# The first RG-LRU segments in the same program order as the last chain of the delta rule

## What was changed

The RG-LRU tasks are put into the same list as the delta rule's, so that both share one block of the program on every engine. The first seven segments (`NL`) are spread over 81 list units (`TL`), from 25 units after the last projection slot. The gate products `gt` with `sl` and `gm` of a block are placed among the next block's segments, those of block 0 after the delta rule's end. `co`, `ce` and `s16c` of the state chain are placed 1.2 units later, and what follows them with them. Buffers are laid out anew, so that RG-LRU's first buffers take the place of those that the delta rule leaves early; `ended` makes a task wait for the last use of what it overwrites. PSUM banks of `x`, and of `cv` in the first seven segments, come from the two that the delta rule's wide products use in turn.

```diff
 # gdn_order
-                put(t + 1.4, "co", k, x, cc)
-                put(t + 1.9, "ce", k, x, cc)
-                put(t + 2.7, "s16c", k, x, cc)
+                put(t + 2.6, "co", k, x, cc)
+                put(t + 3.1, "ce", k, x, cc)
+                put(t + 3.9, "s16c", k, x, cc)
                 if cc == 1:
-                    put(t + 3.4, "os", k, x)
-                    put(t + 6.0, "orr", k, x)
-                    last = post(next_burst(t + 6.5) + 0.7, last, k, x)
+                    put(t + 4.6, "os", k, x)
+                    put(t + 6.9, "orr", k, x)
+                    last = post(next_burst(t + 7.2) + 0.7, last, k, x)
...
+    for t, task in lru_times(tp + 25.0):
+        put(t, "L", *task)
...
+NL, TL = 7, 81.0
+def lru_times(t0):
-    at = [23.0 * (i // 5) + 5.2 * (i % 5) for i in range(42)]
+    for i in range(47):
+        g, s = i // 5, i % 5
+        at.append(t0 + (TL / NL * i if i < NL else TL + 5.2 * (i - NL) if g < 2 else TL + 16.0 + (6.0 if g > 2 else 1.5 * s) + 23.0 * (g - 2) + 5.2 * s))
...
+        if g == 0:
+            t = t0 + TL + 2.6 * s + (0.8 if s == 4 else 0.0)
+        elif g < 7:
+            t = at[i + 5] - 4.0 if g > 1 else at[10] + 4.2 * s
+        else:
+            t = at[39] + 2.0 * s + (1.6 if s == 4 else 0.0)
+        put(t + 2.8 if s < 4 else t + 1.0, "gt", g, s)
+        put(t + 4.7 if s < 4 else t + 1.9, "sl", g, s)
+        put(t + 5.4 if s < 4 else t + 2.5, "gm", g, s)
...
-        put(t + 1.2, "wl", g + 2, 0)
+        put(t + 1.2, "wx", g + 2, 0)
+        put((t + 24.2 if 0 < g < 7 else t + 1.2 if g else t0 + TL + 16.0), "wg", g + 2, 0)
...
 # what an RG-LRU task waits for
+        ends = dict(proj=[done("conv", 19, 1, 2), done("ssum", 19), done("dec", 19, 0)], kq=[done("co", 17, 1, 1), done("tr", 18, 1)],
+                    inv=[done("uw", 19, 0), done("wc", 19, 0), done("ub", 19, 0)], odd=[done("ub", 18, 1), done("wc", 18, 1)],
+                    all=[done("go", 19, 0), (s0_out, 64 * 8), (pgs_out, 16 * 4)])
...
 # on each engine, here TensorE
                 for task in order:
+                    if task[0] == "L":
+                        if task in wide:
+                            free_bank(task)
+                        lru["pe"](e, q, task[1:])
+                        continue
```

More of the change, by code:

```diff
@@ L278, in dsig, with reuse, check_counts @@
         return Sig(name, self.st.enter_context(self.nc.semaphore(name)), 0)
-    def end_phase(self):
-        self.idle += [(s.sem, s.base + s.n) for s in self.live]
-        self.live = []
+    def reuse(self):
+        self.idle += [(s.sem, s.base + n) for s, n in self.live]
+    def check_counts(self):
+        for s, n in self.live + self.x_in:
+            assert s.n == n, s.name
     def sb(self, ph, name, shape, dt=F32):
@@ L310, in build @@
                 self.phase_gdn(ph, first)
[L311 to L318, removed]
-        return nc
[L321 to L350, removed]
+            self.check_counts()
+        return nc
     def io(self):
@@ L654, in phase_gdn @@
             nm = task[0]
-            if nm in first:
+            if nm in first or nm == "L":
+                if nm == "L" and (task[1] == "x" or task[1] == "cv" and 5 * task[2] + task[3] < NL):
+                    wides.append(task)
                 continue
@@ L675, in phase_gdn @@
                  (1, 2): self.winr[48], (1, 3): self.winr[56]}
[L677 to L681, removed]
+        s0 = sb(ph, "s0", [128, 16, 128])
+        kdm = [sb(ph, "kdm%d" % i, [128, 4, 128], BF16) for i in range(2)]
+        wq32 = sb(ph, "wq32", [128, 2, 16, 2, 8])
+        wsq = sb(ph, "wsq", [128, 2, 128])
+        vn, qs = sb(ph, "gvn", [128, 2, 128], BF16), sb(ph, "gqs", [128, 2, 128])
+        ot = [sb(ph, "got%d" % i, [128, 4, 128]) for i in range(3)]
+        on, junk = sb(ph, "gon", [128, 4, 128], BF16), sb(ph, "gjk", [128, 2, 128], BF16)
+        s32, s16 = sb(ph, "s32", [128, 2, 128]), sb(ph, "s16", [128, 2, 128], BF16)
         kdec = [sb(ph, "gkd%d" % i, [128, 4, 128], BF16) for i in range(4)]
@@ L701, in phase_gdn @@
         row = [sb(ph, "grow%d" % i, [6, 2, 512], BF16) for i in range(2)]
+        kq, vf = [None] * 3, [None] * 2
+        for i in (2, 0, 1):
+            kq[i] = sb(ph, "gkq%d" % i, [128, 4, 2, 2, 128], BF16)
+            if i == 2:
+                vf = [sb(ph, "gvf%d" % i, [128, 4, 2, 128], BF16) for i in range(2)]
         sums = sb(ph, "gsum", [128, 16])
@@ L846, in zcopy @@
                 S[task[0]].up(copy(z[:, 0:176].rearrange("p (s t) -> p s t", t=11)[:, :, 3:11], p3))
+        ends = dict(proj=[done("conv", 19, 1, 2), done("ssum", 19), done("dec", 19, 0)], kq=[done("co", 17, 1, 1), done("tr", 18, 1)],
+                    inv=[done("uw", 19, 0), done("wc", 19, 0), done("ub", 19, 0)], odd=[done("ub", 18, 1), done("wc", 18, 1)],
+                    all=[done("go", 19, 0), (s0_out, 64 * 8), (pgs_out, 16 * 4)])
+        ph.close()
+        self.lru_out = sb(self.st, "lru_out", [128, KC, TT], BF16)
+        with ExitStack() as later_ph:
+            lru = self.phase_lru(later_ph, order, ends, lambda *task: wide[("L",) + task] % 2)
+        self.reuse()
+        with ExitStack() as later_ph:
+            out = self.phase_out(later_ph, lru["done"])
         with nc.Block() as block:
@@ L880, in _ @@
                 q.wait_ge(pgs_out, 16 * 4)
+                out[4](e, q)
             @block.gpsimd
@@ L1429, in _, with phase_lru @@
                                         in_=self.bank(6, 0, 256).rearrange("p (s a t) -> p a s t", a=2, t=8)))
-    def phase_lru(self, ph):
+                out[2](e, q)
+    def phase_lru(self, ph, order, ends, wbank):
         sb, sig = self.sb, self.sig
-        order = lru_order()
+        order = [task[1:] for task in order if task[0] == "L"]
         V, W, w_in = self.vecs, self.W, self.w_in
@@ L1444, in phase_lru, with sgate, slots @@
             num[task] = num[task[0]]
+        ra, bb, sg = [None] * 3, [None] * 3, [[None, None], [None, None]]
+        def sgate(i, h):
+            return sb(ph, "lsg%d_%d" % (i, h), [128, 1024 + 128 * h])
+        def slots(which):
+            for i in which:
+                ra[i], bb[i] = (sb(ph, "l%s%d" % (n, i), [128, 1152]) for n in ("a", "b"))
+        mm = [sb(ph, "lm%d" % h, [128, 1024 + 128 * h]) for h in range(2)]
+        sg[1][1] = sgate(1, 1)
+        sb(ph, "lpad", [128, 384])
+        slots((1, 2))
         dg = [sb(ph, "ldg%d" % i, [128, 4, 128], F32R) for i in range(2)]
@@ L1449, in phase_lru, with ended, cbank, slot_ended @@
         tg = [sb(ph, "ltg%d" % i, [128, 512]) for i in range(2)]
[L1450 to L1454, removed]
+        slots((0,))
+        sg[0][0], sg[0][1], sg[1][0] = sgate(0, 0), sgate(0, 1), sgate(1, 0)
+        t16, hlast = sb(ph, "lt16", [128, 16]), sb(ph, "lhl", [128, 1])
+        dv, av, lv_ = sig("lru_dve"), sig("lru_act"), sig("lru_pool")
         def done(*task):
             return S[task[0]], num[task]
+        def ended(q, *groups):
+            for g in groups:
+                for sg_, n in ends[g]:
+                    q.wait_ge(sg_, n)
+        def cbank(g, s):
+            i = slot(g, s)
+            return wbank("cv", g, s) if i < NL else 2 + i % 2
+        def slot_ended(q, g, h):
+            ended(q, *(("proj", "kq") if (2 * g + h) % 3 == 0 else ("inv",)))
         def before(n, *task):
@@ L1682, in phase_lru, with pool @@
-        return pool, pe, act, dve, done
+        def pool(e, q, task):
+            nm, g, s = task
+            i2 = g % 2
+            if nm == "zi":
+                i = slot(g, s)
+                z = zb[i % 3]
+                ended(q, "proj")
+                q.wait_ge(S["cv"], i - 2)
+                if s == 0:
+                    S[nm].up(e.memset(z[:, 0:3].bitcast(F32), 0.0))
+                elif s < 4:
+                    q.wait_ge(*zc_done(i - 1))
+                    S[nm].up(e.tensor_copy(out=z[:, 0:3], in_=zb[(i - 1) % 3][:, 512:515]))
+                else:
+                    S[nm].up(e.tensor_copy(out=z3(z)[:, :, 0:3], in_=self.lcT[:, g, :].rearrange("p (s i) -> p s i", i=3)))
+            elif nm == "dl":
+                w4 = V[:, V_LCW:V_LCW + 32].rearrange("p (i b) -> p i b", b=8)[:, :, g:g + 1].broadcast_to([128, 4, 128])
+                ended(q, "proj")
+                if g >= 2:
+                    q.wait_ge(*done("cv", g - 2, 4))
+                S[nm].up(e.tensor_tensor(out=dg[i2][:], in0=self.idf[:].unsqueeze(1).broadcast_to([128, 4, 128]), in1=w4, op=ALU.mult))
+            elif nm == "wx":
+                q.wait_ge(*done("x", g - 2, 4))
+                self.load_w(e, 0, i2, self.winr[g] if g < 8 else (self.wbl_d[0], self.winr[49])[g - 8])
+            elif nm == "wg":
+                q.wait_ge(*done("gt", g - 2, 4))
+                self.load_w(e, 0, 2 + i2, self.winr[8 + g] if g < 8 else (self.wbg_d[0], self.winr[57])[g - 8])
+            elif nm == "a2":
+                h = s
+                ended(q, "all")
```

(141 more changed lines are left out.)

249 lines of the change are left out of this document (54 added, 195 removed).

## The computation

```python
u = rms_norm(x, norm_pre)
z = einsum('btd,de->bte', u, w_in)
lru_x, lru_gate, gdn_qkv, gdn_gate, gdn_b, gdn_a, m_lru, m_gdn = split(z)

# RG-LRU branch, 8 blocks of 128 channels
lru_xc = causal_depthwise_conv(lru_x, width 4) + lru_conv_b
r, ig = sigmoid(block_matmul(lru_xc, wa) + ba), sigmoid(block_matmul(lru_xc, wx) + bx)
a = exp(8 * r * log_sigmoid(a_logit))
h = scan(h = a * h + sqrt(1 - a * a) * ig * lru_xc)
lru_out = h * silu(lru_gate)

# gated delta rule, 8 heads, chunks with an inverse T of a triangular matrix
qkv = silu(causal_depthwise_conv(gdn_qkv, width 4))
v_new = u_i - w_i @ S                      # per chunk, in order
o_i = q_i @ S + a_i @ v_new
S = S * exp(g_last) + k_i.T @ v_new
gdn_out = rms_norm(o) * silu(gdn_gate)

merged = sigmoid(m_lru) * (lru_out @ w_br_lru) + sigmoid(m_gdn) * (gdn_out @ w_br_gdn)
y = x + rms_norm(merged @ w_out)
```

## Where the time went without the edit

| | us |
|---|---|
| median of 3 runs | 1481.61 (1476.55 to 1482.73) |
| the profiled execution's own time | 1481.19 |
| span of its slowest core (the 8 cores: 1469.5 to 1479.7) | 1479.7 |
| TensorE busy | 1236.6 (84%) |
| ScalarE busy | 814.2 (55%) |
| VectorE busy | 779.9 (53%) |
| last matmul of the delta rule's projections starts | 897.29 |
| last product of the delta rule starts | 966.02 |
| first product of RG-LRU starts | 970.28 |
| first product of the merge starts | 1166.93 |

### One profiled run, no edit

One profiled execution on the slowest core, in us unless ns is written; L12 is line 12 of the kernel. 1 busy time (PEld: TensorE's weight loads), 2 busy tenths in 40 slices (PEclk: granted clock), 3 DMA queues, 4 the chain that ended last, 5 costly groups with the idle time before them and its releaser, 6 DMA issues. The chain is left out here.

```text
span 1479.7 us, 29933 instructions; the slowest of 8 cores (1469.5 to 1479.7 us)
## 1 busy us (share of the span) xinstructions
PE 1236.6 (84%) x9102; PEld 765.3 (52%) x9102; DVE 779.9 (53%) x1544; ACT 814.2 (55%) x1810; POOL 605.5 (41%) x884
## 2 busy tenths in 40 slices
PE   4799877788877788877888876688888899999996
PEld 3555555555555465565565554544444345444542
DVE  6436666346756446757346657436767722222235
ACT  6456656446666546656446565159999711111165
POOL 4245463425444435454425442224545332222146
PEclk9999997889998999998889998589999999999999
DMA  7600023011013011013011022210101124311067
GB/s 214 124 2 2 2 29 60 6 58 30 2 23 66 6 58 30 3 23 66 6 58 31 2 51 37 61 44 15 29 15 29 30 43 86 58 29 29 18 234 257
DMA packets 46885, 72.80 MB, mean 49 GB/s; under 512 B 3924, under 2 KB 25660, under 8 KB 46556
## 3 DMA queue, kind: packets, MB, share of 16 engines
q1 hardware_dynamic: 34636, 47.26, 10.4%
q0 software_dynamic: 12096, 23.63, 10.1%
HBM read 75.35 MB, written 19.15 MB: 64 GB/s over the span
## 5 line engine op out<-in xcount | busy, mean ns | idle before, releaser
L1009 PE MATMUL ps<-s_xn,s_w 128*128 128x512 bf16 (+1 forms) x1280 | 277.4, 363 | 34.9 <-ACT s_gzb L1330 10.0
L1009 PEld LDWEIGHTS ps<-s_xn,s_w 128*128 128x128 bf16 x1280 | 114.8, 102 | 145.1 <-issue 60.2
L1234 DVE TENSOR_TENSOR s_gpy<-ps,s_gpy 128x512 bf16<-128x512 f32 (+1 forms) x200 | 133.9, 676 | 96.8 <-PE ps L1091 95.5
L1829 ACT ACTIVATE s_ms<-ps 128x512 f32<-128x512 f32 (+1 forms) x80 | 42.1, 534 | 186.4 <-PE ps L1791 173.5
L1024 PE MATMUL ps<-s_gzb,s_gdg 128*128 128x512 f32 (+1 forms) x480 | 135.5, 407 | 8.7 <-ACT s_gkq L1349 2.8
L1854 DVE SCALAR_TENSOR_TENSOR s_mt<-s_ms,ps 128x512 f32<-128x512 f32 (+1 forms) x80 | 48.3, 608 | 172.7 <-PE ps L1791 172.6
L1568 PE MATMUL ps<-s_xn,s_w 128*128 128x512 bf16 (+1 forms) x640 | 131.2, 352 | 4.0 <-PEq L848 3.9
L1791 PE MATMUL ps<-s_xn,s_w 128*128 128x512 bf16 (+1 forms) x640 | 125.1, 349 | 0.0
L1736 POOL TENSOR_TENSOR s_merged<-s_mt 128x512 bf16<-128x512 f32 (+1 forms) x40 | 44.1, 1104 | 172.4 <-DVE s_mt L1854 171.8
L926 POOL TENSOR_TENSOR s_gsq<-s_gkq 128x512 bf16<-128x512 bf16 (+1 forms) x80 | 72.9, 911 | 98.8 <-ACT s_gkq L1349 98.7
L1091 PE MATMUL ps<-s_gpy,s_gpt 128*128 128x128 bf16 x784 | 82.4, 231 | 34.9 <-ACT s_gpy L1385 20.6
(11 more groups left out here) (272 smaller groups left out, 2800.6 us busy)
## 6 DMA issues: line engine op xcount, KB each, us to landing
s_w<-winr POOLq DMA_DIRECT2D x64, 256.0 KB, 4.4
s_xt<-xp SPq DMA_DIRECT2D x16, 512.0 KB, 5.6
s_xn<-xp SPq DMA_DIRECT2D x16, 512.0 KB, 6.6
yp<-s_xn SPq DMA_DIRECT2D x16, 512.0 KB, 4.7
o_sgs<-s_s SPq DMA_DIRECT2D x28, 256.0 KB, 2.3
s_w<-wbl POOLq DMA_DIRECT2D x8, 256.0 KB, 5.4
s_w<-wbg POOLq DMA_DIRECT2D x8, 256.0 KB, 6.1
s_wout<-wout POOLq DMA_DIRECT2D x1, 2048.0 KB, 14.3
```

Of the source, the lines that this page charges most:

```text
L1009: i = e.matmul(self.bank(b, 0, c1 - c0), lhsT=W[hh][j][:, kk, :], rhs=self.xn[:, kk, c0:c1], start=(kk == 0), stop=(kk == KC - 1))
L1234: S[nm].up(e.tensor_tensor(out=py[x][lv % 2][:, 0:n, 1, :], in0=v3(self.bank(half(x, 0), 0, n * 128)), in1=py[x][(lv - 1) % 2][:, 0:n, 1, ...
```

## Timing with the edit

Change in run time: +0.67%.

| | before | after |
|---|---|---|
| median of 5 runs, us | 1479.30 | 1489.63 |
| ratio to the kernel before | 1 | 1.0067, 95% interval 1.0046 to 1.0087 |
| the profiled execution's own time, us | 1481.19 | 1488.76 |
| span of its slowest core, us | 1479.7 | 1487.2 |

The change makes the kernel 0.67% slower. Some runs of most kernels here, one of the five after the change among them (1581.52 us), show one die at a lower granted clock and take some per cent longer: medians are of all runs, ratios leave those out.

What follows compares the result with a forecast made beforehand. It took a chain of small dependent steps to bound the delta rule's end, and ScalarE to bound RG-LRU. Minus 25, plus 9, minus 4 and minus 2 gave minus 22 us: 1459.5 us, range 1443 to 1475.

Steps and rivals of the forecast that it cites:

- What bounds the kernel at the change: Delta rule's end: a chain of small dependent steps sets the time; RG-LRU: ScalarE bounds it, busy 135.84 of 145 us.
- The 31 idle microseconds swallow more than half; I charge 9 us.: Delta rule's tail: TensorE's idle time takes over half of the inserted products; the rest costs 9 us.
- Four and a half segments, 14 us at full clock: Delta rule's tail: about four and a half segments precede the chain's last step; TensorE products about 14 us, 28 at half clock.
- Minus 25 us in the RG-LRU stage: RG-LRU stage: 16 us less at ScalarE's 94% load, 3.9 idle gone, about 5 of slow start and filling gone.
- Minus 2 us for the later second products: Delta rule's state chain: second products a slot later spare part of waits like the 1.62 us one, off the bound; minus 2.
- Minus 4 us from the clock: Delta rule's tail: busier TensorE may in part lift the clock, shrinking steps like the 6.98 us group; minus 4 us.
- The way to the other side: Slower case: clock stays at half, 28 us of inserts land on the chain, later second products delay state steps; about 1490 us, chance 0.06.

## Review

### Why the prediction was wrong

Forecast were 22 us less, to 1459.5 us; measured were about 10 us more. The main cause is that work put beside a chain of dependent steps, on engines that take their instructions in order, was added to the chain instead of filling its gaps: the tail of the delta rule (from the start of its last projection to the last product of its state chain) grew by 22.3 us, from 68.5 to 90.8. The RG-LRU stage behind it (from there to the first product of the merge), which was to get 25 us shorter, got no shorter (200.8 to 203.6), as the order of tasks inside its blocks had changed. A real gain of 20 us in another part of the change hid most of it: with the second products of the state chain placed 1.2 list units later and nothing else changed, the kernel takes 1459.3 us. That is the forecast number, but for another reason, so it does not support the forecast. With those products put back and the rest of the change kept, the kernel took 1504.2 us, 24 us more than before, with a tail of 92.6 us and an RG-LRU stage of 201.5.

**What bounds the kernel at the change.** The reading fits what followed: before, a chain of small steps set the tail, and ScalarE, busy for 94% of it, the RG-LRU stage.

**"The 31 idle microseconds swallow more than half; I charge 9 us."** This step failed first. On one core, from the last projection to the chain's last product, TensorE was idle for 22.8 of 64.6 us with the second products moved alone, and for 28.0 of 92.6 us in the changed kernel. In sum no idle time was used; it grew by 5.2, and 5.7 of these 28.0 us stand in front of RG-LRU's gate products, waiting for ScalarE. RG-LRU's own products in that stretch took 32.5 us (19.0 of projections, 8.3 of convolutions, 5.2 of gate products). The other products shrank by 9.7 us, as the granted clock rose from 0.61 to 0.72. The sum, 32.5 - 9.7 + 5.2, is the 28.0 us by which that core's tail is longer. With the RG-LRU work placed later, so that two projections and one convolution with its gate products were left ahead of the chain's last product, the tail was 69.0 us again and the kernel took 1481.9 us, 8 us less than with all of it beside the chain.

Why the idle time could not be used is in part open. With the second products moved alone, that core's idle time lies in some three dozen gaps, of which the longest is 2.05 us and the next 1.51; a projection takes 1.9 us, or 3.2 to 3.6 where the clock is low, so it is longer than nearly every gap. But with the seven projections cut to an eighth, some 0.5 us each, the idle time stayed too (29.6 us). The length of the inserted task is therefore not the whole reason; the waits of TensorE and ScalarE for each other are another candidate, which was not tested singly.

**Four and a half segments, 14 us at full clock.** The count by the list's numbers was too low: on the slowest core all seven projections, and convolution and gate products of six segments, stand ahead of the chain's last product.

**ScalarE, for which the sum has no term there.** The switch between the function tables of the chain's norm and of RG-LRU's tanh was left out of the sum. The trace shows seven loads of 1.28 us for it in the changed tail. With the tanh of those segments left out the tail is 4.6 us shorter and the time 6.5 us less. The Trainium skill, "ScalarE: Activation LUTs", section "What ACT_TABLE_LOAD costs", gives about 1.28 us for the load, which agrees with these rows, and a drain of 1.38 us beside it, which no row here shows: loads follow on the instruction before and lead into the next within 0.05 us where nothing else is waited for. With seven eighths of the seven projections left out the tail is 6.9 us shorter and the time 8 us less. If the two add up, they explain under half of the 26 us between the tail of the changed kernel and that with the second products alone. The rest would, by the sum above, lie in the convolutions, the gate products and the waits around them; these were not taken away singly, and no run shows it.

**Minus 25 us in the RG-LRU stage.** This step failed second: the sum kept the stage's 94% load of ScalarE and had no term for the order within a segment, which changed. In the changed kernel ScalarE reaches the recurrence's tanh directly behind the bias copies from which TensorE has yet to make its input, and does the SiLU gate's tanh only afterwards; once in a block a table load of 1.28 us stands behind that wait as well. A block takes 25.8 to 27.3 us in the middle of the stage instead of 24.2. On one core the first block's scan starts 19 us behind the chain's last product instead of 41, and the last block's 207.3 us behind it against 207.1: a lead of 22 us is lost block by block. With the gates put 4 list units later, so that the SiLU tanh stands between copies and recurrence again, a block takes 24.2 us, the stage 190.8, and the kernel 1478.2 us, about 12.6 us less than the changed kernel. That the gates come a block later was not to blame for the pace. It leaves a debt at the end: in that kernel the last block's scan follows the one before it by 27.9 us, against 20.2 with the second products moved alone, as the gates of the last two blocks are still to be done. So even in the old order the stage is 10 us shorter than before, not 25.

**Minus 2 us for the later second products.** The direction was right and the size ten times too small: the wait for the new values in front of them, 16.0 us between 60 and 860 us, fell to 0.4, and the last projection came 17 us earlier with this part alone. The forecast saw the 1.62 us wait in the rows but called it off the bound. TensorE is the engine that all three overlapped parts of the delta rule share, and here its wait was on the bound.

**Minus 4 us from the clock.** The direction was right and the size too small (9.7 us in the products other than RG-LRU's). The group of 32 state products that the forecast named did not shrink: 6.98 us before, 6.84 after, both at a granted clock of 0.50.

**The way to the other side.** The sentence on the slower case priced it at about 1490 us, with all inserted products on the chain, which is close to what came (1489.6), in part by luck: it took the later second products for a cost, where they gained 20 us, and did not see the order inside the RG-LRU stage. It was given a chance of 0.06, because the idle share was read as room.

### What to carry to other kernels

The sum of the idle time inside a dependency chain is not room: here 32.5 us of products put into a chain with 22.8 us of idle time used none of it. Before moving work there, compare the length of one inserted task, at the clock granted in that stretch, with the single gaps, and count the waits and the table switches that it brings to a shared ScalarE; then time a run with the work placed behind the chain. When tasks are moved in a static order, check each engine's sequence inside one repeated unit: a task that stood in a round trip between two engines was doing its work there for free. When a change has several parts, time each part alone: here one part gained 20 us, and the rest, which cost 24 us before that gain was counted, made the whole a loss of 0.67%.

### What the runs showed of the hardware

Less TensorE work did not mean as much less time: with 15.5 us of projections taken out of one core's tail, the granted clock fell from 0.72 to 0.67, the rest of the products took 5.3 us longer, one third of the saving, and the tail fell by 8.6 us.

The state products with 16 columns are slow in the tail because of the clock. In the kernel before, 32 of them take 6.98 us there at a granted clock of 0.50, and 3.64 us at 1.00 in an earlier unit of the delta rule (core 1, first line at 324.91 us):

```profile
324.91 3.64 PE L1156 MATMUL ps<-s_wq,s_s 128*128 128x16 f32 x32
...
936.42 6.98 PE L1156 MATMUL ps<-s_wq,s_s 128*128 128x16 f32 x32 [1.51 <-DVE s_got L1268]
```

In the changed kernel's tail they still take 6.84 us, at 0.50, although an RG-LRU gate product stands directly in front of them.
